# Picking experts for the dense tiles first in a hybrid attention, S5 and PEER layer

## The edit

VectorE now picks the heads of tiles 2 and 3 during the queries of the second group, with one row after each, and finishes their gates there; tile 1's heads come after that, with its softmax last. ScalarE's exponentials move accordingly. Gate writes start at gather 50 instead of 121, three to a gather instead of four to three gathers, so the last stands at gather 135 instead of 313. The first gate load is put at gather 150 instead of 316, and piece q is weighed at item 190 + 14 q instead of 328 + 12 q.

```diff
-        SCATTER, SCATTERS = 121, 2 * SLOTS
-        GATE_LOAD = 316
-        MULT_AT = tuple(328 + 12 * q for q in range(PIECES))
+        SCATTER, SCATTERS = 50, 2 * SLOTS
+        GATE_LOAD = 150
+        MULT_AT = tuple(190 + 14 * q for q in range(PIECES))
...
-            return {0: 0, 1: 8, 2: 16, 3: 16}[t] + (h + 1 if t < 2 else 2 * h + t - 1)
+            return {0: 0, 1: 24, 2: 8, 3: 8}[t] + (h + 1 if t < 2 else 2 * h + t - 1)
...
+                            if grp and m in (6, 10, 14):
+                                n2 = (6, 10, 14).index(m)
+                                gate_exponentials(1 + n2, slice(0, 2), slice(2 * n2, 2 * n2 + 2))
...
-                        if a == 2:
-                            gate_exponentials(1, slice(1, 2), slice(0, PH))
-                        if a in (20, 32, 44, 56):
-                            n = (20, 32, 44, 56).index(a)
-                            gate_exponentials(2 + n, slice(0, 2), slice(2 * n, 2 * n + 2))
+                        if a == 6:
+                            gate_exponentials(4, slice(0, 2), slice(6, 8))
+                        if a == 48:
+                            gate_exponentials(5, slice(1, 2), slice(0, PH))
...
-                        while sent < SCATTERS and r >= SCATTER + (3 * sent) // 4:
+                        while sent < SCATTERS and r >= SCATTER + sent // 3:
...
                     for h in range(PH):
+                        choose_head(2, h)
+                        rows(1)
+                        choose_head(3, h)
+                        rows(1)
+                        if h % 2:
+                            gates_ask(slice(0, 2), slice(h - 1, h + 1))
+                        if h in (3, 5, 7):
+                            gates_finish(h // 2, slice(0, 2), slice(h - 3, h - 1), 2)
+                    rows(2)
+                    gates_finish(4, slice(0, 2), slice(6, 8), 2)
+                    for h in range(PH):
                         choose_head(1, h)
                         rows(5)
                     gates_ask(slice(1, 2), slice(0, PH))
-                    for h in range(PH):
-                        choose_head(2, h)
-                        if h == 0:
-                            rows(5)
-                            gates_finish(1, slice(1, 2), slice(0, PH), 1)
-                        else:
-                            rows(2)
-                            if h % 2 == 1 and h > 1:
-                                gates_finish(h // 2 + 1, slice(0, 2), slice(h - 3, h - 1), 2)
-                            rows(3)
-                        choose_head(3, h)
-                        rows(5)
-                        if h % 2:
-                            gates_ask(slice(0, 2), slice(h - 1, h + 1))
-                    rows(17)
-                    gates_finish(5, slice(0, 2), slice(6, 8), 2)
+                    rows(100)
+                    gates_finish(5, slice(1, 2), slice(0, PH), 1)
                     rows(X_AT[0] + 5 - done[0])
```

## The computation

```python
def _peer(h, w_qp, sub_keys, expert_u, expert_v):
    t = h.reshape(T, D)
    q = (t @ w_qp).reshape(T, PEER_HEADS, 2, PEER_SUB_DIM)
    s = jnp.einsum('thic,ikc->thik', q, sub_keys)
    top_s, top_i = lax.top_k(s, PEER_TOPK)
    cand = top_s[:, :, 0, :, None] + top_s[:, :, 1, None, :]
    best_s, best = lax.top_k(cand.reshape(T, PEER_HEADS, PEER_TOPK * PEER_TOPK), PEER_TOPK)
    i0 = jnp.take_along_axis(top_i[:, :, 0], best // PEER_TOPK, axis=-1)
    i1 = jnp.take_along_axis(top_i[:, :, 1], best % PEER_TOPK, axis=-1)
    experts = i0 * PEER_N_KEYS + i1
    gates = jax.nn.softmax(best_s, axis=-1)
    ...
        u = expert_u[ec]
        v = expert_v[ec]
        act = jax.nn.gelu(jnp.einsum('td,thkd->thk', tc, u), approximate=False)
        return jnp.einsum('thk,thkd->td', gc * act, v)
```

## Where the time went without the edit

| | |
|---|---|
| median of 3 runs | 3943.5 us (3941.22 to 3943.89) |
| the profiled execution's own time | 3930.78 us |
| its span | 3929.0 us |
| TensorE busy | 3277.6 us (83%) |
| VectorE busy | 2438.6 us (62%) |
| GpSimd busy | 1615.8 us (41%) |
| DMA moved | 1108.41 MB, mean 282 GB/s |

### Its profile

The page is one execution under the profiler, slowest core; times in us unless marked ns, Lnnn a source line. Parts: engine busy times, 40 slices in busy tenths (PEclk is TensorE's granted clock), DMA queues, the critical chain, the costliest instruction groups (busy, mean ns, idle before and its releaser), DMA issues.

```text
span 3929.0 us, 30229 instructions
## 1 busy us (share of the span) xinstructions
PE 3277.6 (83%) x11390; PEld 2131.2 (54%) x11390; DVE 2438.6 (62%) x3686; ACT 368.7 (9%) x817; POOL 1615.8 (41%) x1003
## 2 busy tenths in 40 slices
PE   3898988899987896899999999991004999999996
PEld 3743333486645785558888888880001444444442
DVE  6438999827723388688988544444447556555564
ACT  0112222112220100101000000000000000000000
POOL 0005666401000022234478888888886223222220
PEclk9899999995578998899999999995556999999998
DMA  9642221349536876688999999997669999999993
GB/s 284 196 129 64 86 77 53 106 148 323 161 130 212 291 247 256 245 328 355 410 386 397 377 377 377 379 355 235 202 209 398 417 417 419 417 417 418 418 419 150
DMA packets 377936, 1108.41 MB, mean 282 GB/s; under 512 B 62864, under 2 KB 264128, under 8 KB 272448
## 3 DMA queue, kind: packets, MB, share of 16 engines
q0 software_dynamic: 119872, 574.80, 38.7%
q1 hardware_dynamic: 257920, 531.68, 37.5%
HBM read 1068.48 MB, written 37.93 MB: 282 GB/s over the span
## 4 chain that ended last, share of the span: by engine, by line
PE 56%; issue 9%; DVE 2%; DMA 1%; ACT 0%; DVEq 0%; PEldq 0%
PE ps L1298 23%; PE ps L1309 22%; PE ps L1249 6%; PE ps L1276 6%; DMA wring<-in_w_qp 1%; DVE small L1473 1%; DMA wring<-in_expert_v 1%; PE ps L1233 0%; ACT area L1326 0%; DVE resid L1491 0%; DVE resid L1492 0%; DVE resid L1484 0%; DVE area L1484 0%; DVE region_b L1590 0%; DVE wring L1655 0%
## 5 line engine op out<-in xcount | busy, mean ns | idle before, releaser
L1298 PE MATMUL ps<-area,wring 128*128 128x256 f32 x4096 | 884.3, 379 | 0.6 <-ACT resid L1348 0.6
L1298 PEld LDWEIGHTS ps<-area,wring 128*128 128x128 f32 x4096 | 778.2, 190 | 106.5 <-ACT resid L1348 0.8
L1309 PE MATMUL ps<-wring 128*128 128x512 f32 x1024 | 444.4, 596 | 351.3 <-issue 342.8
L1405 POOL DMA_INDIRECT region_b<-in_expert_u,picks x211 | 350.8, 1663 | 776.0 <-DVE hidden L1590 372.6
L1590 DVE CUSTOM_DVE_ANT_0 region_b<-region_b,area 128x2048 f32<-128x2048 f32 x211 | 478.4, 2291 | 248.7 <-DMA region_b<-in_expert_u,picks 246.5
L1607 DVE SCALAR_TENSOR_TENSOR area<-region_b,small,area 128x2048 f32<-128x2048 f32 x167 | 392.4, 2351 | 300.7 <-DMA region_b<-in_expert_v,picks 299.6
L1412 POOL DMA_INDIRECT gmat<-small,picks x256 | 520.5, 2033 | 78.1 <-issue 78.1
L1309 PEld LDWEIGHTS ps<-wring 128*128 128x128 f32 x1024 | 195.9, 192 | 599.0 <-issue 589.6
L1309 PE MATMUL ps<-wring,area 128*128 128x512 f32 x1024 | 440.1, 592 | 0.0
L1405 POOL DMA_INDIRECT region_b<-in_expert_v,picks x169 | 236.6, 1400 | 382.3 <-DVE area L1607 355.6
L1309 PEld LDWEIGHTS ps<-wring,area 128*128 128x128 f32 x1024 | 194.6, 190 | 244.9 <-issue 244.7
(11 more groups left out here) (276 smaller groups left out, 3372.2 us busy)
## 6 DMA issues: line engine op xcount, KB each, us to landing
wring<-in_expert_ut SPq DMA_DIRECT2D x128, 1024.0 KB, 8.5
wring<-in_expert_v SPq DMA_DIRECT2D x128, 1024.0 KB, 9.1
wring<-in_w_ada SPq DMA_DIRECT2D x48, 2048.0 KB, 9.4
wring<-in_w_in SPq DMA_DIRECT2D x16, 2048.0 KB, 9.7
wring<-in_w_out SPq DMA_DIRECT2D x16, 2048.0 KB, 8.9
wring<-in_w_qp SPq DMA_DIRECT2D x16, 2048.0 KB, 9.8
gmat<-zero POOLq DMA_DIRECT2D x16, 1024.0 KB, 16.3
resid<-in_x SPq DMA_DIRECT2D x8, 1024.0 KB, 12.5
```

Source lines behind the costliest of these rows:

```text
L1298: mm = pe.matmul(ps[:, a % 8, 0:DT], w[:, k, :], h2T_rest[:, k, P:3 * P], start=(k == 0), stop=(k == KD - 1))
L1309: mm = pe.matmul(ps[:, n, :], piece[q % KEEP][:, j, P * (n // 4):P * (n // 4 + 1)], stream[i % NSTREAM][:, 512 * (n % 4):512 * (n % 4 + 1) ...
L1405: pool.indirect_dma_start(gather_buf[b], None, table, bass.IndirectOffsetOnAxis(ap=index, axis=0))\
```

## Expected

Gathers and DMA, at about 418 GB/s, were to set the end: 230 us of transfer lost less 195 returned is 35 us later, span 3965, time about 3978. It predicted 3975 us, range 3930 to 4015.

## On the chip

Run time went up by 0.63%.

The changed kernel takes 3965.2 us (median of 4 runs, 3962.3 to 3968.7) against 3942.4 us of the kernel before on the same occasions: a ratio of 1.0063, 95% interval 1.0045 to 1.0080. It is slower by 0.6%, 23 to 25 us. The profiled execution took 3968.7 us, and its span is 3966.9 us, 38 us longer than the span before. The spans differ by more than the medians, since the profiled execution of the kernel before (3930.8 us) lay 12 us under its median.

A forecast was written before the change was run, and what follows sets the result against it.

The forecast's parts named there:

- TensorE's gap between the passes: TensorE's 342 us wait for gate writes between the two dense passes: most of it goes, and gathers then set the end.
- The sum: Whole kernel: 230 us of transfer lost less 195 us returned, a net 35 us later, span 3965 us.
- Picks during the queries: Up to 1815 us: about gather 62 instead of 88, 65 us of transfer lost.
- The stretch of writes: From 1815 to about 2475 us: DMA moves about 280 GB/s instead of 385, 165 us of transfer lost.
- From 2450 to 3005 us: After the last write: 144 us back from the old gap, some 16 us from 2475 to 2662 us.
- The end: Last stretch of the kernel, which isn't full: about 35 us come back.
- the dense path: TensorE's two dense passes: the stream restarts at about 2705 us instead of 3005; no stall in the first pass was named.
- the price of a write: GpSimd issuing: a write 2.03 + 0.31 us, three writes and a gather 8.8 us against 5.0 per gather before.
- The rival: Stretch of writes: three writes to a gather go through faster, DMA stays full, about 3880 us; faster was given 0.14.

## Afterwards

### Why the prediction was right, and where its steps missed

**Main cause.** The kernel became slower because GpSimd, which issues gathers and gate writes one after another, now puts three writes before each gather while TensorE streams its first pass. Gathers then come one in about 8 us instead of one in 5. At one in 5 DMA was full (a busy share of 1.02). At one in 8 it moves 273 GB/s against 388 over 635 us, which is 73 MB or 175 us at 418 GB/s; 46 us of this come from a stall of TensorE that the slower gathers cause. The stretch from 2450 us on, with its writes gone and the second pass started earlier, gives back about as much (73 MB up to 3005 us), and the picks during the queries, with one row after each, lose 24 MB more. The controlled runs show it. With four writes to three gathers again, the new order of picks and the start at gather 50 kept and the second pass started 40 us later than in the changed kernel, the time was 0.9856 of the time before, against 1.0063. With the new rate kept and the stall alone taken away it was 0.9964, so the stall is worth 1.0% and the rate itself 1.1%. With the new rate and the old order it was 0.9976, though its second pass started 146 us earlier than before; that run had stalls of its own, 87 us in all.

That GpSimd's issuing sets the pace, and not DMA, is seen where TensorE stands and DMA is little used: a gather still follows a gather only after 7.9 us, as against 8.1 to 8.2 us with the stream running.

**What bounds the kernel.** The prediction said that TensorE's gap between the passes would go but that gathers and DMA would then set the end. That held. With TensorE's stall in the first pass taken away, its second pass started 94 us earlier and the span shrank by 47 us, while the extra 18 MB that had been moved by 3005 us (329 against 316 GB/s over the 1405 us from 1600 us) take 44 us at 418 GB/s. The same sum, against the changed kernel, gives 77 us for four writes to three gathers (339 GB/s) and 165 us for no writes at all (365 GB/s); the spans are shorter by 79 and 167 us. Against the kernel before the sum doesn't hold, since TensorE set the end there: the run with the new rate and the old order was 8 GB/s or 27 us behind it at 3005 us and has the same span.

**The sum.** It said 230 us lost, 195 returned, a span of 3965 us and a time of 3975 (3930 to 4015); the measured span is 3966.9 us, the time 3965.2. It added 13 us from span to time, as the profiled execution before lay that far under its median; this time the profiled one was the slowest of four. The terms:

- Picks during the queries: 65 us said, for 62 gathers at 1815 us instead of 88. The traces have 59 instead of 84 issued. 291 against 179 GB/s over 215 us are 24 MB, 58 us.
- The stretch of writes: 165 us said (for 660 us, up to 2475), 175 measured, but made up otherwise. Without the stall it would have been 85 GB/s over 635 us, 54 MB or 129 us; the stall adds 30 GB/s, 46 us. Of the kernel before, 220 gathers had been issued at 2475 us, not 228, and the last write stood at gather 312, not 313; the sum goes by GB/s and doesn't rest on either.
- From 2450 to 3005 us: 160 us said to come back, 144 from the gap and 16 from before it; 73 MB or 174 us measured, of which 12 MB or 29 us up to 2664 us.
- The end: 35 us said to come back, 22 measured. At 3005 us the changed kernel is 25 MB or 60 us behind, and the span is 38 us longer. The rows end 82 us later: the 60 us, and 22 us more, because before, tiles for TensorE's last 60 us were still to be loaded when the rows were done (an estimate: 9 tiles of 1.05 MB at 418 GB/s). TensorE had set the old end 60 us after the rows, and the last row's closing now adds 16 us: 82 - 60 + 16 = 38 us, the difference of the spans.

**What it missed.** First, it let the dense path run freely. It had the first pass end near 2662 us and the second start at 2705; they met at 2766 us. ScalarE waited 155.6 us for the last dot product of tile 0, since fewer gathers had come by then, and TensorE stood 101 us behind it. With that gelu moved from dense tile 64 to 100 the kernel took 3922.9 us, 0.4% less than before: this one wait turns the sign of the change. It is worth 39 us, more than the 23 to 25 us by which the change lost.

Second, the price of a write was too high. It took 2.03 + 0.31 us, the mean of the kernel before, and said 8.8 us for three writes and a gather (its own terms add up to 8.7); measured are 7.9 to 8.2 us. Going from four writes to three gathers (5.0 to 5.1 us from gather to gather) to three writes to one adds 1.67 writes to a gather and 2.8 to 3.2 us, so a further write costs 1.7 to 1.9 us. The last write came at 2433 us, not 2475, and without the stall the second pass starts at 2672 us, not 2705.

The two misses had opposite signs, so the nearness of the total, and the sign too, are in part luck. Without the stall, which it did not foresee, the same change is 0.4% faster than before, about 3928 us by the ratio (3922 to 3935), at the lower edge of the range that was given. The mechanism that it named, transfers lost in the stretch of writes and won back in the gap, is borne out.

**The rival.** It was that three writes to a gather might go through fast enough to keep DMA full, for 3880 us. They do go through faster than said, but even without the stall DMA has a busy share of 0.92 and moves 303 GB/s, against 1.02 and 388 before.

The share falls by a tenth and the bytes by over a fifth, because the writes take DMA time too. In the stall 144 GB/s come at a share of 0.57 (line below), and in the full stretches 418 come at 1.01, so the 144 alone would take 0.35. The rest, 0.22 of 105 us for 40 writes, is about 0.6 us of all 16 engines a write; the same estimate from the gap before (205 GB/s at 0.66, 52 writes in 200 us) also gives 0.6, and from 2300 to 2500 us before (381 at 1.03, 54 writes) 0.4. Before, 73 of the 256 writes fell after 2664 us, where DMA had room; the change puts them all into the stretch where it has little. So even with faster issuing DMA would have been full at about 345 GB/s there, an estimate from the missing 0.10 of share at 418 GB/s, and not at the 388 of before. No run tested this.

The stretch of the stall in the changed kernel, and one cycle of GpSimd in it (start us, us):

```profile
2280.00:2385.00 105.00, 3.53 (x12) 2.68 (x12) 31.64 (x28) 2.51 (x9) 88.84 (x54) 0.52 0.57 144
```

```profile
2302.51 1.93 POOL L1407 DMA_INDIRECT region_b<-in_expert_u,picks  x1 [0.30 <-issue]
2304.74 1.58 POOL L1414 DMA_INDIRECT gmat<-small,picks  x1 [0.30 <-issue]
2306.62 1.56 POOL L1414 DMA_INDIRECT gmat<-small,picks  x1 [0.30 <-issue]
2308.49 1.55 POOL L1414 DMA_INDIRECT gmat<-small,picks  x1 [0.30 <-issue]
2310.34 1.94 POOL L1407 DMA_INDIRECT region_b<-in_expert_u,picks  x1 [0.30 <-issue]
```

It never waits for anything but the next issue, 0.30 us, while DMA is at 0.57 in that stretch. The Trainium skill, page "Perfetto Trace Analysis", section 'What "DMA-bound" means', names this as a case of its own: the issuing engine's track is full of DMA slices, which are descriptor generation and not data movement. The trace agrees here, with idle times of 0.30 us between the slices. The run without writes fits it, with DMA at 420 GB/s instead of 299 from 2000 to 2280 us, but it takes away the writes' DMA time as well and so can't tell the two apart.

### What to carry to other kernels

When a gap of one engine is closed by hurrying work on another, count the bytes that the second one then doesn't start: where transfers set the end, early idle DMA is as dear as late idle DMA. Change order and rate one at a time, for here the new order with an earlier start of the writes won 1.4%, and the higher rate lost it. And look through every in-order queue for a wait placed by the old pace (here a gelu after tile 64): it moves with the producer it waits for.

### What the hardware showed that I had not expected

- A further indirect write costs less than the mean write. In the cycle above each takes 1.55 to 1.58 us and 0.30 us to the next issue, which agrees with the 1.7 to 1.9 us by which a further write lengthened the cycle. The mean over a kernel was 1.78 us at three to a gather, but 2.03 (before) and 2.07 us (new order, old rate) at four to three: single writes are stretched, to 3.3 us and more, and what the writes take above 1.56 us comes to about 0.65 us a gather in both mixes. So a mean taken from one mix can't be used for another.
- TensorE's stream had little to do with that. The gate writes of the kernel before, with the stream running and at rest (length, busy us and number of writes, clock, DMA share, GB/s), take 1.90 and 2.01 us each:

```profile
2300.00:2500.00 200.00, 102.81 (x54) 1.00 1.03 381
2700.00:2900.00 200.00, 104.39 (x52) 0.50 0.66 205
```

- Gathers alone, with TensorE done, move 422 GB/s in the changed kernel (3700 to 3900 us), 2.5 us apiece, as much as streams and gathers together (418). One gather queue of GpSimd and six buffers are enough to fill DMA when no writes stand between the gathers.
